# Tiles of a chunked recurrence moved from VectorE to GpSimd, a second pair's keys projected early, and eight weight units requested earlier

## The chip, the cores and the metric

The kernel runs on the 8 cores of one Trainium2 chip. The metric is the device time of the slowest core, in microseconds (us); lower is better. Every core works on its own 64 of the 512 positions, recomputes what the recurrence needs of the positions before, and exchanges nothing with the others. The queue names are those of the profile: PE is TensorE, DVE VectorE, ACT ScalarE, POOL GpSimd, SP SyncE.

## The reference

One layer of a hybrid block with width 2048, in float32:

```
mod = silu(c) @ w_mod + b_mod                    # six rows: shift, scale, gate, twice
h = rms_norm(x, g_pre_mix) * (1 + scale) + shift
p = h @ w_in                                     # r, k, v, low-rank inputs, latents of queries and keys
y_rwkv: k, v, r shifted in time; decay w, rate a by low-rank projections
  kk = normalised(k * k_k);  k = k * (1 + (a - 1) * k_a)
  state = state * w - (state . kk) (kk * a) + v k ;  y = state . r     # 16 heads of 64
  group norm, bonus, gate
y_mla: latent attention over chunks of 64, 8 heads
x = x + gate * rms_norm(concat(y_rwkv, y_mla) @ w_out, g_post_mix)
u = h2 @ w_ffn_up; causal convolution of width 3; gelu(gate) * val @ w_ffn_down; norm, gate, add
```

## The kernel before

**First part.** The 16 blocks of h (128 features x 512 positions) come one at a time: VectorE sums two rows of the modulation (`sum_mod`, L798, each a 1 MB load), ScalarE makes the block (L614), VectorE masks it (L804), and TensorE multiplies it in float32 by a piece of the input projection's weights (896 KB: the own positions' columns, L1107, and four column blocks of 128 over all positions, L1111, into banks 7, 0, 1, 2: the low-rank inputs and keys and values of pair 0). The same block is split into a rounded part `h_hi` and a remainder `h_lo`.

**Stages of products.** Keys and values of the other pairs are projected by `product` (L1134), each 128x512, three for each block of h: weights rounded x `h_hi`, rounded x `h_lo`, weight remainder x `h_hi`. A unit of weights (512 KB) serves 24 products: ScalarE rounds it (L605), GpSimd takes the remainder (L581). Stage f makes keys (units 0, 1) and values (units 2, 3) of pair f, the eighth the latents; 96 products in all. Stage 1 runs alone behind the first part, with the preparation of pair 0 between its products.

**Pairs.** Eight pairs of heads follow, `pair(p)`. TensorE's order is written out by hand: the products of the scores of the tiles A, B, K and R (`Ac`, `Bc`, `Kc`, `R`), the triangular solve in five levels (`begin`, `finish`), turns of tiles, the chain over chunks; the gaps between are filled (`fill`) with products of stage p+2. The next pair q = p+1 is prepared beside it: VectorE makes `normed_keys` (kk), `kept_keys`, `learned` (the rate times kk, from the tanh), and the tiles (`a_tile`, `k_tile`, `b_tile`, `r_tile`); ScalarE the tanh of the rate (`iclr_tanh`, L656 and L658), the exponents (L665 to L672) and the evacuations of the solve (`level`, L720, and `turned`, L725). VectorE sums 8 rows of the modulation in each pair. GpSimd makes four remainders in each pair, in the order of units.

**Last period.** In the last pair (p = 7) nothing is prepared; the gaps hold the queries' 16 products in float32 on own positions (`h_own`, made by GpSimd behind the last B tile; L1130), with eight units of 512 KB. SP's queue holds, in this order, the last loads of modulation rows, each waiting for a summed row (L507), the last two query units (L493), then a wait for all 96 rows, and the loads of `w_q` (3 MB, L568) and `w_k` (1 MB, L569), which lie where the modulation rows were.

**Behind it.** The attention stage starts with `w_q` (L1544), later reads `w_k` (L1578) and, between its blocks, multiplies by the output projection. Those weights and all of the feed-forward part's come as a stream of 148 units of 1 MB through 19 slots: eight lie over `h_hi` and `h_lo`, three over the ring of weight units, the others in the work area (`load_stream`, L1412). A unit's load waits until the unit that held its slot has been used. The feed-forward part reads up-projection units (L1917, L1923) and down-projection units (L1844).

## Time and profile before

| what | us |
|---|---|
| median of 3 runs | 1136.26 (1134.61 to 1161.22) |
| the profiled execution's own time | 1135.97 |
| its span on the slowest core (core 5) | 1134.2 |
| spans of the 8 cores | 1118.0 to 1134.2 |
| TensorE busy, core 5 | 1025.1 (90%) |
| VectorE busy | 540.9 (48%) |
| ScalarE busy | 306.2 (27%) |
| GpSimd busy | 109.3 (10%) |

The profiled execution's time is that of its slowest core with what lies around its span. Times in timelines count from the span's start, on core 5 where nothing else is said. TensorE's matmuls are pipelined and their ends modelled, so its busy share is no measure of how full it is; a share of the 16 DMA engines near 1 means that transfers stand in line. Matrix products in float32 leave two records each.

### The profile page before, as it was taken

What the parts mean: (1) busy time and instruction counts of PE and PEld (TensorE: products, weight loads), DVE (VectorE), ACT (ScalarE), POOL (GpSimd) and SP (SyncE); (2) the same over time, 40 slices, a digit from 0 to 9 for tenths busy, and PEclk for the clock granted to TensorE, in tenths of its full rate; (3) what the DMA queues carried; (4) which work ended last, traced back from release to release, by engine and by line L of the source; (5) the groups of instructions that cost most, each with busy time, mean ns of one, the idle gap of its engine ahead of it and who ended that gap; (6) DMA issues with size and microseconds to landing.
All of it is one profiled execution on the core that took longest, in us unless ns stands there. A gap on an engine that the chain in (4) does not pass through costs nothing. (4 is left out here: it accounts for less than half of the span.)

```text
span 1134.2 us, 22107 instructions; the slowest of 8 cores (1118.0 to 1134.2 us)
## 1 busy us (share of the span) xinstructions
PE 1025.1 (90%) x9854; PEld 542.9 (48%) x9854; DVE 540.9 (48%) x875; ACT 306.2 (27%) x596; POOL 109.3 (10%) x53
## 2 busy tenths in 40 slices
PE   4578779999999999899997899979999999999995
PEld 1234336777777776676774474433222222222221
DVE  6666674877878786568688461020111111111002
ACT  3311115434344434243432231111211111111102
POOL 0311102212122120111120000000000000000000
PEclk9889889999999999799999899999999999999998
DMA  9999995347465656445438799998999999999996
GB/s 286 324 323 342 345 342 186 143 178 244 171 212 194 241 184 206 163 166 199 170 135 334 234 339 365 324 354 291 315 342 344 338 340 344 335 341 345 338 341 246
DMA packets 47512, 310.91 MB, mean 274 GB/s; under 512 B 5300, under 2 KB 5300, under 8 KB 15160
## 3 DMA queue, kind: packets, MB, share of 16 engines
q1 hardware_dynamic: 46552, 306.86, 78.5%
q10 hardware_dynamic: 864, 2.62, 0.7%
q8 instruction: 78, 1.28, 0.4%
q14 instruction: 18, 0.15, 0.1%
HBM read 308.41 MB, written 1.05 MB: 273 GB/s over the span
## 5 line engine op out<-in xcount | busy, mean ns | idle before, releaser
L798 DVE CUSTOM_DVE_ANT_0 work<-work,vec 128x2048 f32<-128x2048 f32 x96 | 242.5, 2531 | 43.0 <-DMA work<-in_w_mod 42.9
L1134 PE MATMUL bank<-h_hi,w_parts 128*128 128x512 f32 x512 | 187.9, 431 | 1.8 <-DVE z L785 1.8
L2072 DVE SCALAR_TENSOR_TENSOR ff_conved<-ff_ut,vec,ff_conved 128x64 f32<-128x64 f32 x88 | 24.5, 278 | 302.6 <-ACT ff_conved L2000 302.1
L581 POOL TENSOR_TENSOR w_parts<-w_raw,w_parts 128x1024 fp32r<-128x1024 f32 x32 | 80.8, 2525 | 355.7 <-ACT w_parts L605 355.7
L1134 PEld LDWEIGHTS bank<-h_hi,w_parts 128*128 128x128 f32 x512 | 95.3, 193 | 26.1 <-issue 9.7
L1134 PE MATMUL bank<-h_lo,w_parts 128*128 128x512 f32 x256 | 107.4, 420 | 0.0
L1107 PE MATMUL bank<-piece,work 128*128 128x320 f32 x128 | 50.3, 549 | 38.8 <-DVE work L804 38.8
L1917 PE MATMUL bank<-stream_h,ff_h 128*64 128x512 f32 x328 | 79.3, 604 | 1.7 <-DMA stream_h<-in_w_up 1.6
L1984 ACT ACTIVATE ff_u<-bank 128x512 f32<-128x512 f32 x11 | 6.6, 598 | 246.6 <-PE bank L1923 246.6
L1917 PE MATMUL bank<-work,ff_h 128*64 128x512 f32 x264 | 63.8, 604 | 1.0 <-DMA work<-in_w_up 1.0
L1111 PE MATMUL bank<-work,piece 128*128 128x512 f32 x128 | 60.8, 620 | 0.0
L1107 PEld LDWEIGHTS bank<-piece,work 128*128 128x128 f32 x128 | 28.9, 236 | 62.6 <-DVE work L804 40.3
L1134 PEld LDWEIGHTS bank<-h_lo,w_parts 128*128 128x128 f32 x256 | 49.4, 193 | 11.8 <-issue 3.1
L972 DVE TENSOR_TENSOR z<-bank,con 128x512 f32<-128x512 f32 x40 | 27.7, 692 | 47.9 <-PE bank L1087 47.9
L725 ACT ACTIVATE work<-bank 128x512 f32<-128x512 f32 x40 | 23.9, 599 | 92.3 <-PE bank L1237 72.9
L1917 PEld LDWEIGHTS bank<-stream_h,ff_h 128*64 128x64 f32 x328 | 20.2, 136 | 58.1 <-issue 50.3
L1844 PE MATMUL bank<-work,ff_hid 128*64 128x512 f32 x176 | 41.1, 601 | 4.7 <-DMA work<-in_w_down 3.1
L614 ACT ACTIVATE work<-z,mod,gs 128x512 f32<-128x512 f32 x16 | 13.0, 814 | 115.4 <-DVE gs L928 111.2
L1079 PEld LDWEIGHTS bank<-z 64*64 64x64 f32 x1792 | 32.4, 142 | 24.5 <-issue 15.3
L1923 PE MATMUL bank<-stream_h,ff_h 128*32 128x512 f32 x328 | 43.7, 605 | 0.0
L1079 PE MATMUL bank<-z 64*64 64x64 f32 x1792 | 39.2, 232 | 3.2 <-ACT z L720 3.2
L1111 PEld LDWEIGHTS bank<-work,piece 128*128 128x128 f32 x128 | 26.5, 207 | 28.7 <-issue 27.0
(318 smaller groups left out, 1452.8 us busy)
## 6 DMA issues: line engine op xcount, KB each, us to landing
work<-in_w_mod SPq DMA_DIRECT2D x96, 1024.0 KB, 7.7
stream_h<-in_w_up SPq DMA_DIRECT2D x41, 1024.0 KB, 24.1
work<-in_w_up SPq DMA_DIRECT2D x33, 1024.0 KB, 19.9
work<-in_w_down SPq DMA_DIRECT2D x22, 1024.0 KB, 30.0
w_raw<-in_w_in SPq DMA_DIRECT2D x32, 512.0 KB, 6.3
stream_h<-in_w_down SPq DMA_DIRECT2D x15, 1024.0 KB, 24.9
piece<-in_pieces SPq DMA_DIRECT2D x16, 896.0 KB, 11.8
stream_ring<-in_w_up SPq DMA_DIRECT2D x14, 1024.0 KB, 24.1
```

What stands on the lines that cost most here:

```text
L581: pool.tensor_tensor(m["w_lo"][:, u % 2, :], m["w_raw"][:, u % 2, :], m["w_hi"][:, u % 2, :].bitcast(F32), ALU.subtract).then_inc(s["lo_re ...
L725: act.activation(dst, chunks(b_even), ACT.Copy).then_inc(s["tre"], 1)
L798: dve.tensor_tensor_reduce(buf[:, u % MSLOTS, :], buf[:, u % MSLOTS, :], silu[:], 1.0, vec(m, "b_mod", c), ALU.mult, ALU.add, accum_out=m[ ...
L972: dve.tensor_tensor(crossed(tq), blocks(r_step), on_all(f"m{LEVELS[l]}"), ALU.mult).then_inc(s["t"], 1)
L1079: mm = pe.matmul(out_, lhsT[HALF[h], c, :], rhs[HALF[h], c, :], start=start, stop=start or c >= NCH - 2)
L1107: pe.matmul(bank[3 + j][:, 0:OCOLS], h[:, OWN], w[:, j * OCOLS:(j + 1) * OCOLS], start=n == 0, stop=n == KD - 1)
L1111: mm = pe.matmul(b[:], w[:, at_:at_ + P], h, start=n == 0, stop=n == KD - 1)
L1134: mm = pe.matmul((b_k if j < 2 else b_v)[:], w[:, u % 2, i * P:(i + 1) * P], h[:, k_, :], start=k_ == 0 and n % 3 == 0, stop=k_ == KD - 1 ...
L1844: mm = pe.matmul(bank[c // 2][HALF[c % 2], :], lhs, unit(n)[:, cols(c)], start=first, stop=last)
L1917: pe.matmul(bank[U[g % 2]][HALF[v], :], h2[:, 2 * i + par, HALO:N], unit(n)[:, cols(2 * par + v)], start=i == 0 and par == 0, stop=i == UP ...
L1923: mm = pe.matmul(bank[UH[g % 2]][QUARTER[c], :], h2[:, 2 * i + c // 2, 0:QT], unit(n)[:, cols(c)], start=i == 0, stop=i == UPU - 1)
L2072: dve.scalar_tensor_tensor(out=conved[:, v, j % 4, :], in0=ut[:, v, j % 4, HALO - 1:N - 1], scalar=conv(n, 4 * v + 1), in1=conved[:, v, j ...
```

## The change

1. The pieces of the first part get a fifth column block: keys of pair 1, into bank 6. Stage 1's two key units and their 48 products go; `keys(1)` reads bank 6, and TensorE waits for it ahead of pair 0. In stage 1 values and latents are shifted in another order, and the preparation of pair 0 stands between fewer products.
2. The tiles A and B are made by GpSimd, between its remainders. There they are plain products without a scalar, so the sign of A goes into the scale of the keys (`minus_kk`) and the half of B into a new activation of ScalarE (`a_half`), behind the tanh; `learned` becomes a plain product. New waits keep the sources of A and B until GpSimd has read them.
3. SP issues the first eight units of the stream (over `h_hi` and `h_lo`) behind the last query unit and ahead of the wait for the last modulation row, so ahead of `w_q` and `w_k`.

The diff, cut to its changed lines (left out: room in memory for `minus_kk`, names, a memset):

```diff
@@ -39,7 +39,7 @@
...
 OWN_COLS = 10 * P
-PIECE = OWN_COLS + 4 * P
+PIECE = OWN_COLS + 5 * P
@@ -205,6 +205,7 @@
...
         m["rest_ka"], at = mem.put("rest_ka", [P, NPAIR], F32, at)
+        m["minus_kk"], at = mem.put("minus_kk", [P, NPAIR], F32, at)
@@ -320,7 +321,7 @@
...
 Q_UNITS = KD // 2
-UNITS_IN = 4 * KV_STAGES + Q_UNITS
+UNITS_IN = 4 * KV_STAGES - 2 + Q_UNITS
@@ -414,7 +415,7 @@
...
         IN_OWN = slice(OWN0 - Q0, QB)
-        OCOLS = OWN_COLS // 4
+        OCOLS = (slice(0, T), slice(T, 2 * T), slice(2 * T, OWN_COLS))
@@ -461,7 +462,8 @@
         def stage_unit(f, j):
-            return 4 * (f - 1) + j
+            return 4 * (f - 1) + j - 2
@@ -537,12 +539,10 @@
...
                     sp.dma_start(d["tables"], tables[:]).then_inc(s["kept"], 16)
-            for j in range(2):
+            for j in range(2, 4):
...
-            for j in range(2, 4):
-                load_unit(stage_unit(1, j))
@@ -564,6 +564,11 @@
...
                 load_q(j)
+            sp.wait_ge(s["unit_used"], stage_unit(LAST_STAGE, 0))
+            sp.wait_ge(s["h_own"], 1)
+            for n in range(H_SLOTS):
+                load_stream(sp, m, d, n)
@@ -586,10 +591,45 @@
...
                 scale(n)
-            for u in range(stage_unit(LAST_STAGE, 0)):
+            def a_tile(q):
+                pool.wait_ge(s["e_ex"], q + 1)
+                pool.wait_ge(s["first_one"], 1)
+                pool.wait_ge(s["kk"], q + 1)
+                if q:
+                    pool.wait_ge(s["tr"], 5 * (q - 1) + 2)
+                pool.tensor_tensor(Ac, chunks(kk), chunks(t1), ALU.mult).then_inc(s["ac"], 1)
+            def b_tile(q):
+                pool.wait_ge(s["b"], q + 1)
+                pool.wait_ge(s["e_inv"], q + 1)
+                if q:
+                    pool.wait_ge(s["tr"], 5 * (q - 1) + 4)
+                pool.tensor_tensor(Bc, chunks(a), chunks(L), ALU.mult).then_inc(s["bc"], 1)
+            for u in range(2):
...
+            a_tile(0)
+            b_tile(0)
+            for u in range(2, 4):
+                remainder(u)
+            for p in range(NPAIR):
+                q = p + 1
+                units = [stage_unit(f, j) for f, j in ((p + 2, 2), (p + 2, 3), (p + 3, 0), (p + 3, 1)) if f < LAST_STAGE]
+                if units:
+                    remainder(units.pop(0))
+                if q < NPAIR:
+                    a_tile(q)
+                if units:
+                    remainder(units.pop(0))
+                if q < NPAIR:
+                    b_tile(q)
+                for u in units:
+                    remainder(u)
...
+            pool.wait_ge(s["kc"], NPAIR)
@@ -634,7 +674,7 @@
             def squared_keys(q):
-                act.wait_ge(s["kv"], 2 * q + 1)
+                act.wait_ge(s["kv"], 2 * q + 1 if q else 2)
@@ -657,11 +697,15 @@
...
                    .then_inc(s["t2"], 1)
+                act.wait_ge(s["t2"], q + 1)
+                act.activation(a, a, ACT.Identity, scale=-0.5, bias=m["eps"][:, 3:4]).then_inc(s["a_half"], 1)
...
+                    act.wait_ge(s["ac"], q)
+                    act.wait_ge(s["bc"], q)
@@ -691,11 +735,11 @@
...
             rounded(KD - 1)
-            round_unit(stage_unit(1, 0))
+            round_unit(stage_unit(1, 2))
...
-            for n in range(4):
-                act.activation(own[:, n * OCOLS:(n + 1) * OCOLS], bank[3 + n][:, 0:OCOLS], ACT.Copy).then_inc(s["own"], 1)
-            round_unit(stage_unit(1, 1))
+            for n, of in enumerate(OCOLS):
+                act.activation(own[:, of], bank[3 + n][:, 0:of.stop - of.start], ACT.Copy).then_inc(s["own"], 1)
+            round_unit(stage_unit(1, 3))
@@ -703,13 +747,12 @@
...
             decay_tanh(0)
-            round_unit(stage_unit(1, 2))
...
-            for f, j in ((1, 3), (2, 0), (2, 1)):
-                round_unit(stage_unit(f, j))
+            for j in range(2):
+                round_unit(stage_unit(2, j))
@@ -819,7 +862,7 @@
...
                 elif f < KV_STAGES:
-                    shifted(k, b_k[:], 8 + f, "kv")
+                    shifted(k, (b_k, bank[6])[f][:], 8 + f, "kv")
@@ -852,11 +895,16 @@
...
                 dve.wait_ge(s["sw"], q + 1)
+                if q:
+                    dve.wait_ge(s["bc"], q)
...
-                dve.scalar_tensor_tensor(out=kk, in0=k, scalar=vec(m, "k_k", q), in1=b_odd[:], op0=ALU.mult,
+                if q:
+                    dve.wait_ge(s["ac"], q)
+                dve.scalar_tensor_tensor(out=kk, in0=k, scalar=m["minus_kk"][:, q:q + 1], in1=b_odd[:], op0=ALU.mult,
@@ -873,15 +921,8 @@
             def learned(q):
-                dve.scalar_tensor_tensor(out=a, in0=a, scalar=1.0, in1=kk, op0=ALU.add, op1=ALU.mult).then_inc(s["b"], 1)
-            def a_tile(q):
-                dve.wait_ge(s["e_ex"], q + 1)
-                dve.wait_ge(s["first_one"], 1)
-                if q:
-                    dve.wait_ge(s["tr"], 5 * (q - 1) + 2)
-                dve.scalar_tensor_tensor(out=Ac, in0=chunks(kk), scalar=-1.0, in1=chunks(t1), op0=ALU.mult,
-                                         op1=ALU.mult).then_inc(s["ac"], 1)
+                dve.wait_ge(s["a_half"], q + 1)
+                dve.tensor_tensor(a, a, kk, ALU.mult).then_inc(s["b"], 1)
@@ -889,13 +930,6 @@
...
                 dve.tensor_tensor(Kc, chunks(k), chunks(L), ALU.mult).then_inc(s["kc"], 1)
-            def b_tile(q):
-                dve.wait_ge(s["b"], q + 1)
-                if q:
-                    dve.wait_ge(s["tr"], 5 * (q - 1) + 4)
-                dve.scalar_tensor_tensor(out=Bc, in0=chunks(a), scalar=0.5, in1=chunks(L), op0=ALU.mult,
-                                         op1=ALU.mult).then_inc(s["bc"], 1)
@@ -915,7 +950,9 @@
...
             dve.tensor_scalar(m["rest_ka"][:], vec_k_a, -0.5, 1.0, ALU.mult, ALU.add).then_inc(s["silu"], 1)
-            dve.wait_ge(s["silu"], 3)
+            dve.tensor_scalar(m["minus_kk"][:], m["vec"][:, VEC["k_k"]:VEC["k_k"] + NPAIR], -1.0, None,
+                              ALU.mult).then_inc(s["silu"], 1)
+            dve.wait_ge(s["silu"], 4)
@@ -935,13 +972,14 @@
...
             dve.wait_ge(s["kept"], 16)
+            dve.wait_ge(s["block_used"], KD)
+            shifted(lat2[:], bank[7][:], 26, "lat")
+            values(0)
+            shifted(lat3[:], bank[0][:], 27, "lat")
...
-            shifted(lat2[:], bank[7][:], 26, "lat")
-            shifted(lat3[:], bank[0][:], 27, "lat")
...
-            values(0)
@@ -951,12 +989,10 @@
...
             learned(0)
-            a_tile(0)
...
-            b_tile(0)
+            keys(1)
...
-            keys(1)
@@ -1016,7 +1052,6 @@
...
                     learned(q)
-                    a_tile(q)
@@ -1032,7 +1067,6 @@
...
                 if ahead:
-                    b_tile(q)
@@ -1103,10 +1137,10 @@
...
                 w, h = m["piece"][slot], tmp[:, n % 4, :]
-                for j in range(4):
-                    pe.matmul(bank[3 + j][:, 0:OCOLS], h[:, OWN], w[:, j * OCOLS:(j + 1) * OCOLS], start=n == 0,
+                for j, of in enumerate(OCOLS):
+                    pe.matmul(bank[3 + j][:, 0:of.stop - of.start], h[:, OWN], w[:, of], start=n == 0,
...
-                for j, b in enumerate((b_odd, b_even, b_k, b_v)):
+                for j, b in enumerate((b_odd, b_even, b_k, b_v, bank[6])):
@@ -1121,7 +1155,7 @@
...
                 if f < LAST_STAGE and x % (2 * UNIT_PRODUCTS) == 0:
-                    pe.wait_ge(s["kv"], 2 * (f - 1) + 1 + x // (2 * UNIT_PRODUCTS))
+                    pe.wait_ge(s["kv"], 2 * (f - 1) + 1 + x // (2 * UNIT_PRODUCTS) if f > 1 else 1)
@@ -1184,33 +1218,35 @@
...
             pe.wait_ge(s["h_lo"], KD)
-            for x in range(6):
+            for x in range(48, 54):
...
-            pe.wait_ge(s["own"], 4)
+            pe.wait_ge(s["own"], 3)
...
-            for x in range(6, 24):
+            for x in range(54, 58):
...
-            for x in range(24, 36):
+            for x in range(58, 64):
...
-            for x in range(36, 44):
+            for x in range(64, 70):
...
-            for x in range(44, 56):
+            for x in range(70, 76):
...
-            for x in range(56, 72):
+            for x in range(76, 86):
...
-            for x in range(72, STAGE_PRODUCTS):
+            for x in range(86, STAGE_PRODUCTS):
...
+            pe.wait_ge(s["kv"], 3)
@@ -1508,7 +1544,7 @@
...
             sp.dma_start(wv[:], d["w_v"]).then_inc(s["loaded_v"], 16)
-            for n in range(AT_WQ):
+            for n in range(H_SLOTS, AT_WQ):
@@ -2130,10 +2166,10 @@
...
     pieces = np.concatenate([w[:, :1024], w[:, lo[2]:lo[3]], w[:, lo[0]:lo[1]], rope_lo, w[:, lo[1]:lo[2]], rope_hi,
-                             w[:, 1024:1024 + P], w[:, 2048:2048 + P]], 1).reshape(KD, P, PIECE)
+                             w[:, 1024:1024 + P], w[:, 2048:2048 + P], w[:, 1024 + P:1024 + 2 * P]], 1).reshape(KD, P, PIECE)
...
-        parts += [w[:, g * 1024 + p * P:g * 1024 + (p + 1) * P] for g in range(1, 3)]
+        parts += [w[:, g * 1024 + p * P:g * 1024 + (p + 1) * P] for g in range(1 if p > 1 else 2, 3)]
```

## Rows read from the trace of the kernel before

**Rows 1.** Span and granted clock by core (us, share of full speed).
```profile
core 0: 1120.0 us, clock 0.966
...
core 5: 1134.2 us, clock 0.959
```

**Rows 2.** The page's 40 slices: busy tenths of the DMA engines.
```profile
DMA  9999995347465656445438799998999999999996
```

**Rows 3.** Windows, core 5: length, busy us per engine, PEclk, DMA share, GB/s.
```profile
210.09:594.60 384.51, 370.31 (x6014) 276.01 (x6013) 287.53 (x390) 154.33 (x277) 73.15 (x28) 0.96 0.53 187
...
769.80:1125.10 355.30, 346.29 (x1893) 95.29 (x1892) 41.71 (x190) 56.30 (x150) 0.00 (x0) 1.00 0.98 335
```

**Rows 4.** Timeline of PE, first part's end and stage 1: start, us, instruction.
```profile
177.15 3.60 PE L1111 MATMUL bank<-work,piece 128*128 128x512 f32 x8
...
204.31 0.48 PE L1134 MATMUL bank<-h_hi,w_parts 128*128 128x512 f32 x1
...
210.09 1.16 PE L1079 MATMUL bank<-z 64*64 64x64 f32 x64
```

**Rows 5.** Timeline of DVE, same stretch.
```profile
180.88 0.75 DVE L783 TENSOR_SCALAR z<-bank,omm 128x512 f32<-128x512 f32 x1 [5.60 <-PE bank L1111]
...
203.73 0.29 DVE L871 SCALAR_TENSOR_TENSOR work<-work,vec,z 128x66 f32<-128x66 f32 x1
```

**Rows 6.** Timeline of ACT, same stretch.
```profile
190.08 1.05 ACT L605 ACTIVATE w_parts<-w_raw 128x1024 fp32r<-128x1024 f32 x1
...
197.41 0.82 ACT L658 ACTIVATE z<-z,rest_ka,half 128x512 f32<-128x512 f32 x1
...
198.38 0.61 ACT L668 ACTIVATE z<-z 128x504 f32<-128x504 f32 x1
```

**Rows 7.** GpSimd products of tile z: ns min/median/max, first and last start.
```profile
L576 POOL TENSOR_TENSOR z<-z,work x16: 1260/1269/3207, 38.4 to 138.7; 128x512 f32<-128x512 f32 x16
```

**Rows 8.** Timeline of GpSimd, one remainder of two successive pairs.
```profile
281.70 2.39 POOL L581 TENSOR_TENSOR w_parts<-w_raw,w_parts 128x1024 fp32r<-128x1024 f32 x1 [15.79 <-ACT w_parts L605]
...
333.82 2.39 POOL L581 TENSOR_TENSOR w_parts<-w_raw,w_parts 128x1024 fp32r<-128x1024 f32 x1 [15.80 <-ACT w_parts L605]
```

**Rows 9.** Timeline of PE, two waits in the pairs (idle before, releaser).
```profile
226.62 0.69 PE L1079 MATMUL bank<-z 64*64 64x64 f32 x32 [0.45 <-ACT z L720]
...
470.31 0.36 PE L1064 MATMUL bank<-work,con 64*64 64x64 f32 x1 [3.15 <-issue]
```

**Rows 10.** Timeline of DVE, a short product beside a GpSimd remainder.
```profile
574.66 1.90 DVE L871 SCALAR_TENSOR_TENSOR work<-work,vec,z 128x66 f32<-128x66 f32 x1
```

**Rows 11.** Timeline of SP's DMA issues in the last period.
```profile
624.25 0.90 SPq L493 DMA_DIRECT2D q_raw<-in_w_in  x2
...
638.72 0.33 SPq L568 DMA_DIRECT2D work<-in_w_q  x1
...
639.09 1.42 SPq L569 DMA_DIRECT2D work<-in_w_k  x1
```

**Rows 12.** DMA issues: KB each, median us from issue to landing.
```profile
work<-in_w_q SPq DMA_DIRECT2D x1, 3072.0 KB, 12.1
...
work<-in_w_k SPq DMA_DIRECT2D x1, 1024.0 KB, 15.9
```

**Rows 13.** Windows of core 5, columns as in rows 3.
```profile
632.60:638.60 6.00, 6.00 (x45) 2.60 (x44) 6.00 (x6) 1.26 (x4) 0.00 (x0) 1.00 0.06 23
...
770.00:775.00 5.00, 5.00 (x32) 1.09 (x28) 0.48 (x3) 1.55 (x6) 0.00 (x0) 1.00 0.33 51
...
850.00:900.00 50.00, 50.00 (x276) 14.64 (x276) 7.48 (x34) 9.37 (x26) 0.00 (x0) 1.00 1.00 341
```

**Rows 14.** Timeline of PE in the attention stage.
```profile
649.47 3.71 PE L1533 MATMUL bank<-z,con 128*128 128x512 f32 x4
...
655.00 7.36 PE L1544 MATMUL bank<-z,work 128*128 128x66 f32 x64
...
676.12 1.88 PE L1588 MATMUL bank<-z,work 128*128 128x512 f32 x4
```

7 lines of the change are left out of this document (4 added, 3 removed).

## The prediction

> **What bounds the kernel now.** I read the cores first: core 5 is the slowest, and it lies 14 us behind core 0 [rows 1]. The page's slices of DMA share come next: the first part (to about 181 us) and everything from about 640 us on sit at nine tenths or more, the stretch between at about a half [rows 2]. The windows by stage say what to make of that [rows 3]. In the paired stages TensorE is busy for 370.3 of 384.5 us while DMA engines are half idle: there TensorE is the bound, VectorE (287.5 us) isn't. In the feed-forward part TensorE is busy for 346.3 of 355.3 us and the DMA engines for 0.98 of it, so both are near their end. That part is the one in which an early stream could pay, so its start has to be looked at closely: in the first 5 us after 770 us the DMA engines are busy for 0.33 only [rows 13]. All 19 slots are then full or about to be, and the next transfer waits until TensorE gives back a slot. From there on the end follows TensorE's arrival at the feed-forward part, not the time at which the stream began. Last, the order of SP's queue around 624 to 640 us [rows 11].
>
> **1. First part: 64 KB more in each piece.** Sixteen pieces of 64 KB are 1.05 MB; at the saturated rate of 341 GB/s [rows 13] that is 3.1 us, and this stretch is saturated [rows 2]. TensorE gets two more records of 128x512 for each piece, at 3.60/8 = 0.45 us [rows 4]; 14 of the 16 lie under the wait for data, the last two pieces run back to back behind the last data, so 2 x 0.9 = 1.8 us stand on the path. The first part ends 4.9 us later.
>
> **2. Stage 1: 48 products and two units less.** From the first part's end (VectorE's first shift starts at 180.88, [rows 5]) to the first pair (210.09, [rows 4]) are 29.2 us. 24 products run from 204.31 to 210.09, 0.24 us each [rows 4], so 48 are worth 11.4 us and TensorE alone would need 17.8. Then the chain of pair 0's preparation is late next: shifts, tanh, norms, exponents, then the tiles. Before, its exponents start at 198.38, 17.5 us in [rows 6]. Of what stands ahead of them a rounding goes (1.05 us, [rows 6]) and some 1 us in which the chain stood behind products, and the new halving comes in (0.75 us, the step between the starts of such an activation and the next, [rows 6]): 197.1. Behind them lie the second product of the keys, a tile by GpSimd, a short product, the rates, B by GpSimd, K and R: 0.7 + 0.3 + 0.7 + 1.27 + 0.7 + 0.2 = 3.9 us with hand-overs of some 0.5, where 1.27 is GpSimd's 128x512 product [rows 7], 0.3 the short one [rows 5]. Pair 0 then starts 20.7 us in, and values now stand ahead of the first product, where keys stood, which costs nothing further. I take 21.0: 8.2 us gained; the bounds are 11.4 (TensorE's work alone) and 3 (should every hand-over behind the exponents be queued behind GpSimd's two remainders). With part 1: **-3.3 us**, between -6.5 and +2.
>
> **3. The pairs: A and B to GpSimd, one activation more.** VectorE loses two products in each of seven pairs. It isn't the bound, and A, B, K and R were ready long before TensorE asked for them, so this is worth nothing. The two GpSimd products (2 x 1.27 us) stand between remainders; GpSimd is busy for 73 of 384 us [rows 3]. The cost comes from ScalarE: the halving of the rates follows the tanh in the same stretch of its queue in which it turns the second level of the triangular solve, and at that very place TensorE waits for it already, 0.45 us in each pair [rows 9]. TensorE's queue is in order and full everywhere else, so what comes on top isn't regained: 7 x 0.7 = **+4.9 us**; 0 if the activation hid behind something, 5.7 if it takes the full 0.82 us [rows 6]. Behind it in ScalarE's queue the next rounding has microseconds to spare.
>
> **4. Last period: eight units ahead of the query weights.** What SP issues is queries' last two units at 624.25, then nothing until the last modulation row is summed (638.72), then w_q and w_k [rows 11]. Between, the DMA engines run dry: a share of 0.06 from 632.6 to 638.6 [rows 13]. The change puts eight units (8.39 MB) into this gap, but the gap holds 6.0 x 341 = 2 MB of them. The rest stands ahead of w_q. That one queue serves in the order of issue shows in w_q and w_k: issued 0.4 us apart, w_q (3 MB) lands after 12.1 us, w_k (1 MB) after 15.9, 3.8 us behind it and not before it [rows 12]. So: free at 632.6, eight units 24.6 us, w_q (3.15 MB) 9.2 us, landed at 666.4 instead of 650.8. The first product that reads it starts at 655.00, right behind its forerunner [rows 14]. TensorE waits **11.4 us**. It then restarts at 1.2 GHz: after the wait before this stage a four-record group took 3.71 us where the same group takes 1.88 at 2.4 GHz [rows 14], and such a restart costs some 2.6 us. w_k has room (it follows 3.1 us behind, and is read 14 us after w_q). What the head start buys: units are never waited for in the attention stage, and at the feed-forward part's start the slots are full already, so nothing; rather, the DMA engines stand idle a little earlier, up to 3 us of work that is missing at the end; I take 1. Sum of the part: **+15.0 us**, bounds 0 and +18.
>
> By the Trainium skill's page "DMA: Bandwidth & Descriptors" (Queues, rings and completion order) each DMA engine goes round robin between queues that have work. ScalarE's queue issues the rotary tables (512 KB) while w_q would stand in SP's; by that rule w_q would land 1.5 us later still and the sum would be 1.5 us more. No row shows it, and I leave it out.
>
> **Sum.** The profiled execution took 1135.97 us with a span of 1134.2; the median of the runs is 1136.26, so the same. 1135.97 - 3.3 + 4.9 + 15.0 = 1152.6; I say **1152 us**, 1.4% slower. A measurement of this kernel tells about 2% from no change.
>
> **Rivals.**
> (A) w_q isn't held up: if its transfer is served beside the units, or DMA engines move much more than 341 GB/s there, it lands in TensorE's shadow (4 us of room). Then 1135.97 - 3.3 + 4.9 = 1138. Against it: w_k behind w_q.
> (B) Faster: the head start pays. The mechanism is the transfer that ends last: if the slots are not full as the feed-forward part begins, each microsecond of the dry gap that is filled (6.0) moves the last landing forward; with w_q in time and the activation hidden, 1135.97 - 3.3 - 6.0 = 1127. It decides from the point at which DMA share in the first 5 us of the feed-forward part is near 1; it was 0.33.
> (C) Slower still: VectorE and GpSimd hold each other up. A product of 66 columns on VectorE takes 1.90 us beside a remainder [rows 10], 0.29 without [rows 5]: a VectorE operation with two SBUF inputs waits till GpSimd's ends. Two more GpSimd products in each pair can hold VectorE 1.27 us each; if one of the two falls on the step that TensorE waits for in the solve, 7 x 1.27 = 8.9 us on top: 1161. Against: A falls beside a modulation sum that has room, B into a wait of VectorE's. The Trainium skill has the same rule ("GPSIMD Engine Reference", Key points: contention with VectorE instructions with two SBUF inputs), and the trace agrees; it advises VectorE for such products.
> (D) Core 5 carries waits that are not the change's: three times TensorE stopped without a releaser, 3.15 us in one case [rows 9], and its seven pairs and what follows took 384.5 us where seven undisturbed ones, 52.12 us apart [rows 8], take 364.8. If they go elsewhere, 1152 becomes 1145. This is within the forecast's own range.
>
> **Chances.** Forecast 0.50 (its own range 1143 to 1160), A 0.17, B 0.13, C 0.14, and 0.06 for what I haven't thought of, half on each side. The range takes in B and C but for their outer parts: 1126 to 1163. Faster by over 2% (under 1113.5): 0.04. Slower by over 2% (above 1159): 0.20, most of C and the forecast's upper end. Within: 0.76.
>
> **What would show it.** Step 1: the first part ends near 185.7 on core 5. Step 2: the first pair starts 21 us behind it. Step 3: TensorE's wait for the second level's turn is 1.1 to 1.2 us, not 0.45, and pairs come 52.8 us apart. Step 4: w_q lands some 27 us after its issue, TensorE waits 10 us or more ahead of the first product of queries with the clock at half after it, and the DMA share is low for the first 5 us or more of the feed-forward part. Wrong it would be if w_q landed before TensorE asked, or if the feed-forward part became shorter than 364 us.

## The result, and the profile after

The changed kernel took **1168.9 us** (median of 4 runs), the kernel before, on the same chip, 1135.4 us. The ratio is 1.029, with a 95% interval of 1.024 to 1.033: slower, by some 33 us. One of the four runs (1254.3 us) had one die at a lower clock and is left out of the ratio; the median of the other three is 1167.7 us. The forecast was 1152 us with a range of 1126 to 1163; the result lies above the range.

The spans of the slowest and of the fastest core, which answer to [rows 1]. The whole distribution moved, not one core: the median of the eight spans went from 1124.7 to 1159.7 us.

```profile
core 1: 1165.8 us, clock 0.954
...
core 6: 1152.2 us, clock 0.945
```

The 40 slices of the page (of core 1, the slowest): granted clock and DMA share. Beside [rows 2] look at the slices 23 and 24 (641 to 700 us): the granted clock is at 0.7 in both, and from the second of them on the DMA engines stand at 6, 5 and 6 tenths, where they were at 9 without a break.

```profile
PEclk9889998998999999999999779998999999999999
DMA  9999996356465646556369965698999999999996
```

To see where the time went I cut each of the eight cores at the same marks: the first shift by VectorE behind the last piece (end of the first part), the first product of each pair that reads R (L1313 here, L1277 before; it stands 1.0 us behind the pair's first product, 1.7 us where TensorE runs at 1.2 GHz), the first attention product, the first product that reads w_q, the first product of the feed-forward part. Medians over the eight cores, in us (they don't add up to the spans to the last tenth, being medians):

| stretch | before | after | difference | forecast |
|---|---|---|---|---|
| first part | 180.3 | 188.1 | +7.8 | +4.9 |
| stage 1 | 30.2 | 25.9 | -4.3 | -8.2 |
| seven pairs | 367.5 | 376.6 | +9.1 | +4.9 |
| last period | 53.4 | 53.8 | +0.4 | 0 |
| first attention product to first w_q product | 7.5 | 20.4 | +12.9 | +11.4 |
| from there to the feed-forward part | 113.7 | 123.1 | +9.4 | +2.6 |
| feed-forward part | 369.1 | 371.1 | +2.0 | +1.0 |

No stretch has the other sign, and every one is worse than forecast, by 0.4 to 6.8 us. The rows follow, all of core 1.

**The wait for w_q.** SP issues the eight units at 623.84 and w_q at 640.64, while [rows 11] had w_q behind an empty queue:

```profile
622.20 1.54 SPq L495 DMA_DIRECT2D q_raw<-in_w_in  x2
623.84 4.99 SPq L1448 DMA_DIRECT2D stream_h<-in_w_out  x8
640.64 0.33 SPq L573 DMA_DIRECT2D work<-in_w_q  x1
```

The landings (KB, us from issue) beside [rows 12]: 28.3 us for w_q instead of 12.1.

```profile
work<-in_w_q SPq DMA_DIRECT2D x1, 3072.0 KB, 28.3
work<-in_w_k SPq DMA_DIRECT2D x1, 1024.0 KB, 31.7
```

TensorE in the attention stage, beside [rows 14]. The first w_q product waits 12.96 us, and then 64 products take 13.92 us that took 7.36 before; the next two groups take 2.07 and 5.29 us (1.11 and 3.95 in the kernel with w_q first, below).

```profile
650.97 3.16 PE L1569 MATMUL bank<-z,con 128*128 128x512 f32 x4
...
668.97 13.92 PE L1580 MATMUL bank<-z,work 128*128 128x66 f32 x64 [12.96 <-DMA work<-in_w_q]
682.68 2.07 PE L1585 MATMUL bank<-z,con 128*128 128x264 f32 x4
684.68 5.29 PE L1591 MATMUL bank<-z,work 128*64 128x66 f32 x64
```

Windows of the same core (length, busy us by engine, PEclk, DMA share, GB/s): for ten microseconds behind the wait the granted clock is 0.50, which is 1.2 GHz, and in the ten behind those the DMA engines are busy for 0.17 of the time only.

```profile
670.00:680.00 10.00, 10.00 (x49) 10.00 (x48) 0.00 (x0) 0.39 (x1) 0.00 (x0) 0.50 1.00 365
680.00:690.00 10.00, 10.00 (x83) 9.05 (x83) 3.45 (x1) 1.74 (x4) 0.00 (x0) 0.62 0.17 71
```

**Stage 1.** The last piece's ten records and VectorE's first shift, beside [rows 4] and [rows 5]:

```profile
182.14 4.45 PE L1145 MATMUL bank<-work,piece 128*128 128x512 f32 x10
```

```profile
186.74 0.75 DVE L826 TENSOR_SCALAR work<-bank,omm 128x512 f32<-128x512 f32 x1 [6.79 <-PE bank L1145]
...
205.69 1.20 DVE L919 SCALAR_TENSOR_TENSOR work<-work,vec,z 128x66 f32<-128x66 f32 x1
...
209.64 2.00 DVE L934 TENSOR_TENSOR work<-work 128x66 f32<-128x66 f32 x1
```

GpSimd beside it: A, B, and then two remainders in a row.

```profile
205.36 1.44 POOL L601 TENSOR_TENSOR z<-z 128x512 f32<-128x512 f32 x1 [13.99 <-ACT z L712]
...
207.56 1.68 POOL L609 TENSOR_TENSOR z<-z 128x512 f32<-128x512 f32 x1 [0.76 <-DVE z L925]
...
209.21 4.68 POOL L586 TENSOR_TENSOR w_parts<-w_raw,w_parts 128x1024 fp32r<-128x1024 f32 x2
```

What TensorE waits for at the start of pair 0 is L934, r_tile: 66 columns, 0.22 us in most pairs, here 2.00 us beside the remainders, and queued behind the two passes of the second keys.

**The pairs.** TensorE at the start of pair 0; at the turn of the second level, which answers to [rows 9]; and in pair 1:

```profile
211.79 1.16 PE L1113 MATMUL bank<-z 64*64 64x64 f32 x64 [2.06 <-DVE work L934]
...
230.66 0.69 PE L1113 MATMUL bank<-z 64*64 64x64 f32 x32 [1.21 <-ACT z L763]
...
270.61 0.68 PE L1113 MATMUL bank<-z 64*64 64x64 f32 x29
273.94 0.33 PE L1113 MATMUL bank<-z 64*64 64x64 f32 x3 [2.64 <-issue]
```

The wait at the turn went from 0.45 to 1.21 us, as forecast. Pair 0 took 54.6 us here and not 52.8, and pair 1 took 58.9: within one run of 32 like products TensorE stops for 2.64 us, with no releaser shown, and then runs at about half clock. The two windows show DMA engines full around the stop and the clock after it:

```profile
268.00:274.00 6.00, 3.36 (x41) 2.12 (x41) 3.54 (x9) 1.44 (x3) 2.04 (x1) 1.00 1.01 255
274.00:280.00 6.00, 6.00 (x56) 5.51 (x57) 2.77 (x6) 0.82 (x2) 0.00 (x0) 0.55 0.49 175
```

Open after this comparison: how much of the attention stage's loss is the order of the queue and what sizes the slow stretch; what the first part's 7.8 us are; what holds stage 1; whether the pairs lose to the halving, to GpSimd, or to something that isn't the change's.

### The profile page after: what moved, and what is told of

Read it like the earlier page. It is cut to its first block and busy times, and to the rows that moved or that the text cites. A ratio compares the mean times of both kernels' runs of the same rounds, so it can differ in the third digit from the quotient of the medians.

```text
span 1165.8 us, 22042 instructions; the slowest of 8 cores (1152.2 to 1165.8 us)
## 1 busy us (share of the span) xinstructions
PE 1036.5 (89%) x9806; PEld 539.3 (46%) x9806; DVE 530.9 (46%) x861; ACT 309.5 (27%) x601; POOL 125.7 (11%) x67
## 5 line engine op out<-in xcount | busy, mean ns | idle before, releaser
L841 DVE CUSTOM_DVE_ANT_0 work<-work,vec 128x2048 f32<-128x2048 f32 x96 | 239.7, 2503 | 48.3 <-DMA work<-in_w_mod 48.3
L1168 PE MATMUL bank<-h_hi,w_parts 128*128 128x512 f32 x480 | 177.0, 433 | 3.3 <-DVE work L828 3.3
L586 POOL TENSOR_TENSOR w_parts<-w_raw,w_parts 128x1024 fp32r<-128x1024 f32 x30 | 74.7, 2492 | 292.3 <-ACT w_parts L645 292.3
L1168 PEld LDWEIGHTS bank<-h_hi,w_parts 128*128 128x128 f32 x480 | 89.8, 194 | 27.1 <-issue 11.2
L1168 PE MATMUL bank<-h_lo,w_parts 128*128 128x512 f32 x240 | 101.8, 424 | 0.0
L1141 PE MATMUL bank<-piece,work 128*128 128x512 f32 (+1 forms) x96 | 48.0, 646 | 35.0 <-DVE work L847 35.0
L1145 PE MATMUL bank<-work,piece 128*128 128x512 f32 x160 | 72.7, 602 | 0.0
L1168 PEld LDWEIGHTS bank<-h_lo,w_parts 128*128 128x128 f32 x240 | 46.7, 195 | 12.1 <-issue 4.1
L1141 PEld LDWEIGHTS bank<-piece,work 128*128 128x128 f32 x96 | 20.4, 226 | 68.5 <-DVE work L847 37.1
L1113 PE MATMUL bank<-z 64*64 64x64 f32 x1792 | 37.4, 223 | 13.2 <-ACT z L763 8.5
L1145 PEld LDWEIGHTS bank<-work,piece 128*128 128x128 f32 x160 | 31.4, 196 | 32.6 <-issue 31.5
```

The lines of the kernel that those rows point to most:

```text
L586: pool.tensor_tensor(m["w_lo"][:, u % 2, :], m["w_raw"][:, u % 2, :], m["w_hi"][:, u % 2, :].bitcast(F32), ALU.subtract).then_inc(s["lo_re ...
L841: dve.tensor_tensor_reduce(buf[:, u % MSLOTS, :], buf[:, u % MSLOTS, :], silu[:], 1.0, vec(m, "b_mod", c), ALU.mult, ALU.add, accum_out=m[ ...
L1113: mm = pe.matmul(out_, lhsT[HALF[h], c, :], rhs[HALF[h], c, :], start=start, stop=start or c >= NCH - 2)
L1141: pe.matmul(bank[3 + j][:, 0:of.stop - of.start], h[:, OWN], w[:, of], start=n == 0, stop=n == KD - 1)
L1145: mm = pe.matmul(b[:], w[:, at_:at_ + P], h, start=n == 0, stop=n == KD - 1)
L1168: mm = pe.matmul((b_k if j < 2 else b_v)[:], w[:, u % 2, i * P:(i + 1) * P], h[:, k_, :], start=k_ == 0 and n % 3 == 0, stop=k_ == KD - 1 ...
```

## The experiments

Each edit is against the changed kernel if nothing else is said. Ratios are to the kernel before, run on the same chip. "Median core" is the median of the eight spans of the profiled run.

### w_q ahead of all units

```diff
-            sp.wait_ge(s["unit_used"], stage_unit(LAST_STAGE, 0))
-            sp.wait_ge(s["h_own"], 1)
-            for n in range(H_SLOTS):
-                load_stream(sp, m, d, n)
             sp.wait_ge(s["mod_summed"], MODS)
...
-            for n in range(H_SLOTS, AT_WQ):
+            for n in range(0, AT_WQ):
```

> The changed kernel with its last part undone: all eight stream units over h are issued behind w_q and w_k again, and the first two parts (second keys in the first part; GpSimd makes A and B) stay. Theory 1 (the prefetch holds w_q and the clock that is lost behind that wait costs far more than the 2.6 us of the forecast): on core 1 the stretch from the first attention product to the first w_q product falls from 20.4 to the 7.5 us of the kernel before, the stretch from there to the feed-forward from 123.1 to about 114, and the run is about 22 to 24 us shorter than the changed kernel, 1145 us. Theory 2 (only the wait itself is the prefetch's; the slower w_q stretch is a consequence of other traffic or of the whole chip running at a lower clock): the first stretch falls by 12.9 us, the second by no more than 3, 1153 to 1156 us. Theory 3 (the prefetch gives a good part back in the feed-forward, so that undoing it costs there): the feed-forward is more than 3 us longer than in the changed kernel.

Measured: 1145.4 us, ratio 1.006 (1.002 to 1.011). First attention product to first w_q product 7.5 us, from there to the feed-forward part 114.5 (123.1 in the changed kernel), feed-forward part 371.4. Theory 1. The wait is gone on all eight cores, and with it the slow stretch; rows of core 1 as above:

```profile
659.33 7.36 PE L1575 MATMUL bank<-z,work 128*128 128x66 f32 x64
666.52 1.11 PE L1580 MATMUL bank<-z,con 128*128 128x264 f32 x4
667.56 3.95 PE L1586 MATMUL bank<-z,work 128*64 128x66 f32 x64
```

The three groups alone are 13.92 + 2.07 + 5.29 - 7.36 - 1.11 - 3.95 = 8.9 us: nothing else in the second stretch got longer (123.1 - 114.5 = 8.6 us in the medians). So the last part costs 12.9 + 8.6 = 21.5 us, and buys nothing in the feed-forward part: it takes 371.4 us with the eight units behind w_q and 371.1 with them ahead.

### Four units, and six, ahead of w_q

```diff
-            for n in range(H_SLOTS):
+            for n in range(4):        (and 6)
...
-            for n in range(H_SLOTS, AT_WQ):
+            for n in range(4, AT_WQ): (and 6)
```

> The changed kernel with four stream units ahead of w_q instead of eight; the other four stand behind w_q and w_k. Half the bytes ahead: w_q lands about 12 us earlier than with eight. Theory 1 (the cost is the wait for w_q, and the slow w_q stretch hangs on the length of that wait): the wait of TensorE for w_q is 0 to 2 us instead of 13, the w_q products run at the granted clock of the kernel before, and the run is 19 to 23 us shorter than the changed kernel, within 2 us of the kernel with none ahead. Theory 2 (units that land during the last period hurt by themselves, by contention with it or by a later w_k): the run stays 5 us or more above the kernel with none ahead.

> The changed kernel with six stream units ahead of w_q instead of eight. Four units made TensorE wait no more than 0 to 4 us (first attention product to first w_q product 7.8 us in the median core, 10.5 us on core 6), eight made it 20 us. Two units more are 2 MB, at 345 GB/s 6.1 us: that stretch becomes 14 us on most cores. Theory 1 (what follows a wait is a stretch at 1.2 GHz of fixed length, whatever the length of the wait: core 6 with four units waited for 3.8 us and its next stretch was 122.9 us as with eight): the stretch from the first w_q product to the feed-forward is 121 to 124 us on every core that waited; the run is 5 to 7 us shorter than the changed kernel, 1162 us. Theory 2 (the loss grows with the wait): the stretch is 117 to 119 us and the run 1156 to 1158 us.

Measured: four units 1147.9 us, ratio 1.010 (1.006 to 1.014); six units 1155.2 us, ratio 1.022 (1.020 to 1.023). With four, seven cores wait 0 to 1.1 us; core 6 waits longer:

```profile
636.78 1.97 PE L1565 MATMUL bank<-z,con 128*128 128x66 f32 x8 [3.12 <-ACT z L1671]
...
647.27 13.58 PE L1580 MATMUL bank<-z,work 128*128 128x66 f32 x64 [3.75 <-DMA work<-in_w_q]
660.64 2.07 PE L1585 MATMUL bank<-z,con 128*128 128x264 f32 x4
662.64 4.92 PE L1591 MATMUL bank<-z,work 128*64 128x66 f32 x64
```

A wait of 3.75 us gives the same 13.58, 2.07 and 4.92 us as one of 12.96. The next core with four units, 0.97 us late, pays nothing:

```profile
642.99 7.36 PE L1580 MATMUL bank<-z,work 128*128 128x66 f32 x64 [0.97 <-DMA work<-in_w_q]
650.19 1.11 PE L1585 MATMUL bank<-z,con 128*128 128x264 f32 x4
651.23 3.95 PE L1591 MATMUL bank<-z,work 128*64 128x66 f32 x64
```

Over all 15 profiled kernels of this case, eight cores each, the stretch from the first w_q product to the feed-forward part falls in two groups with nothing between: 112.2 to 115.2 us in the 63 core profiles where TensorE waited 0 to 1.1 us for w_q, 120.0 to 124.9 us in the 57 where it waited 3.8 to 17.6 us. No wait between 1.1 and 3.8 us occurred. Theory 1 for the six units: the loss is a step and not a slope. Theory 1 for the four holds on seven of eight cores as to the wait; core 6 contradicts its second half, that the slow stretch hangs on the length of the wait, and the run is 2.5 us above the one with none ahead, where 2 was the bound. With six, the cores waited 4.5 to 9.0 us, the stretch ahead was 14.4 us as expected and the one behind it 122.8. The run came out 7 us shorter than its 1162; 3.8 us of this lie in stretches that the edit doesn't touch (first part 186.5 us, stage 1 25.1, last period 52.4), and the kernel before was some 3 us shorter on this chip, too.

### w_q and w_k in ScalarE's queue

```diff
-            sp.dma_start(wq[:], d["w_q"]).then_inc(m["loaded_q"], 16)
-            sp.dma_start(wk[:], d["w_k"]).then_inc(m["loaded_k"], 16)
...
             for p in range(NPAIR):
                 pair(p)                                      # ScalarE
+            act.wait_ge(s["mod_summed"], MODS)
+            act.dma_start(wq[:], d["w_q"]).then_inc(m["loaded_q"], 16)
+            act.dma_start(wk[:], d["w_k"]).then_inc(m["loaded_k"], 16)
```

> The changed kernel with its eight units ahead, but w_q and w_k are issued from ScalarE's DMA queue (behind its last pair, on the same wait for the last modulation sum), so that they don't stand behind the units in SP's. Theory 1 (the two queues share the DMA engines, as the Trainium skill says in its page on DMA bandwidth and descriptors, section Queues, rings and completion order: round robin among queues that have work): w_q takes half of the rate from 641 us on while units are still under way, 3.15 MB at 172 GB/s are 18 us, so it lands near 659 instead of 669 us in the changed kernel, and TensorE's wait is 3 us instead of 13. The stretch behind it is still at 1.2 GHz, so the run is 9 to 10 us shorter than the changed kernel, 1159 us. Theory 2 (the DMA engines serve in the order of issue whatever the queue): w_q lands as in the changed kernel, 669 us, and the run is the same. Theory 3 (the new queue is served first): it lands 12 us behind its issue, as in the kernel before, TensorE doesn't wait, and the run is 20 us shorter, 1148 us.

Measured: 1155.0 us, ratio 1.023 (1.019 to 1.028). TensorE waits 4.3 to 6.0 us instead of 11.9 to 15.9. On core 1 w_q is issued at 636.86 into ScalarE's queue, while the units issued from 618.89 on and, behind them in SP's queue, w_v and three further units are under way; it lands after 18.2 us:

```profile
work<-in_w_q ACTq DMA_DIRECT2D x1, 3072.0 KB, 18.2
```

```profile
655.15 13.92 PE L1581 MATMUL bank<-z,work 128*128 128x66 f32 x64 [4.53 <-DMA work<-in_w_q]
```

Neither 12 to 13 us as when alone nor 28 as when queued: half of 345 GB/s for 3.15 MB gives 18.2. Theory 1. The two queues share the engines, which is also what the Trainium skill states ("DMA: Bandwidth & Descriptors", Queues, rings and completion order). Half is the mean only: from issue to landing ScalarE's queue (w_q, w_k and then the tables) moved 3.48 MB and SP's 2.71, but its share of the engines' time was 0.26 from 638 to 642 us and 0.84 in the four after. The same sharing fits the wait in the changed kernel: 12.9 us more, not 11.4. There the 0.52 MB of rotary tables in ScalarE's queue moved between 648.3 and 658.3 us on core 1, before w_q had landed; 0.52 MB at 345 GB/s are the 1.5 us that the forecast had named and left out. No run takes the tables away. The step behind the wait is unchanged (122.8 us), so a shorter wait that is still a wait saves only its own length.

### A and B back to VectorE

The diff is the change's middle part in reverse: a_tile and b_tile are VectorE's scalar_tensor_tensor again, the halving goes, GpSimd runs its remainders in one row.

> The changed kernel with its middle part undone: VectorE makes A and B as before, no halving by ScalarE, GpSimd runs its remainders in one row; the other two parts stay. Theory 1 (halving ahead of level 1 is what makes a steady pair 52.8 instead of 52.1 us, and GpSimd's queue adds a stall of pair 0): the seven pairs fall from 376.6 to 368 us, stage 1 gets shorter by 1 to 2 us as r_tile no longer stands behind two remainders sharing the port, the run is 8 to 11 us shorter than the changed kernel, 1158 to 1161 us. Theory 2 (the pairs are longer for another reason, such as the second stage's units landing later or a TensorE that runs at half clock behind a shorter first part): the pairs fall by no more than 3 us and the run is within 4 us of the changed kernel. Rival C of the forecast (VectorE and GpSimd hold each other) says that VectorE's own busy time in a pair falls too although it gets two more operations.

Measured: 1158.1 us, ratio 1.018 (1.009 to 1.027). Seven pairs 367.5 us in the median core, which is the value of the kernel before to the tenth; stage 1 27.1 us (25.9); so with the middle part the pairs' whole +9.1 us goes. Theory 1 for the pairs; for stage 1 it is wrong: it doesn't get shorter without GpSimd's A and B. Of the 1.2 us that it is longer, 0.4 lie ahead of pair 0's first product (25.4 us behind the first part, 25.0 in the changed kernel); the others come from TensorE running the 64 products behind it at the lower clock. Every pair 1 is between 52.1 and 53.2 us. The last period got 0.2 us longer here; over all kernels it is 53.4 to 56.2 us in the median core where VectorE makes A and B in the pairs and 50.8 to 53.8 us where GpSimd does.

### The halving behind level 1

On the kernel with w_q first:

```diff
                 act.activation(t2, a, ACT.Identity, ...)
-                act.wait_ge(s["t2"], q + 1)
-                act.activation(a, a, ACT.Identity, scale=-0.5, ...)
...
                 level(1)
                 turned(1, AW[:, :, 0:CH])
+                if ahead:
+                    halved(q)          # for pair 0: behind exponents(0)
```

> The changed kernel with w_q first again (as in the run before) and one more edit: ScalarE halves the learned rate's tile behind level 1 of the pair before, not ahead of it; for pair 0 behind the exponents. Against the kernel with w_q first alone (steady pair 52.8 us, seven pairs 378.6 us, 1145.4 us): Theory 1 (the 0.7 us in a steady pair are the halving in front of the copy that TensorE waits for): a steady pair takes 52.1 us, the seven pairs 4 to 5 us less, the run 1140 us. Theory 2 (GpSimd's later A and B set the pair): the steady pair stays at 52.8 us. Theory 3 (the odd stalls in pairs 1 and 3, which the changed kernel has and the one with A and B on VectorE has not, come from GpSimd's remainders standing behind A and B in its queue): they stay, and the pairs are still 3 us or more over 367.5.

Measured: 1133.5 us, ratio 1.0015 (0.9995 to 1.0035), where w_q first alone had 1.006. The wait is back at the 0.45 us of [rows 9], two successive pairs of core 5, 52.08 us apart:

```profile
278.73 0.69 PE L1113 MATMUL bank<-z 64*64 64x64 f32 x32 [0.46 <-ACT z L761]
...
330.81 0.69 PE L1113 MATMUL bank<-z 64*64 64x64 f32 x32 [0.45 <-ACT z L761]
```

Steady pairs 52.8 to 52.1 us: Theory 1, 7 x 0.7 = 4.9 us as in the forecast. The seven pairs take 370.1 us, 8.5 less; what goes beyond the 4.9 lies mostly in pair 1, whose stop varies from profile to profile. Theory 3 in part: pair 1 still takes 58.2 us on core 0 and 56.1 on core 7, and its stop is there, but the pairs are 2.6 us over 367.5, not 3 or more:

| pair 1 of the eight cores, us | lowest | median | highest |
|---|---|---|---|
| before | 52.1 | 52.1 | 52.1 |
| changed | 52.8 | 56.4 | 59.1 |
| A and B on VectorE | 52.1 | 52.1 | 53.2 |
| w_q first, halving later | 52.1 | 52.9 | 58.2 |

### r_tile ahead of the second keys

On the kernel with w_q first:

```diff
             k_tile(0)
-            keys(1)
             r_tile(0)
+            keys(1)
```

> The changed kernel with w_q first again and one more edit: in the stage before pair 0 VectorE makes r_tile ahead of the second keys' three passes, not behind them. Against the kernel with w_q first alone (that stage 25.9 us, pair 0 54.5 us on most cores, 1145.4 us): Theory 1 (r_tile is what TensorE waits for there, 2.06 us, as it runs for 2.00 us beside GpSimd's two remainders where it takes 0.21 us alone; and the wait leaves TensorE at 1.2 GHz in pair 0): the stage is 1.5 to 2 us shorter and pair 0 takes 52.8 us, in total 3 to 4 us less, 1142 us. Theory 2 (the second keys are then what TensorE waits for, or GpSimd's remainder delays the keys instead): the stage is no more than 0.5 us shorter.

Measured: 1139.5 us, ratio 1.006 (1.003 to 1.008). Stage 1 takes 23.8 us (25.9), and pair 0 takes 52.8 us on all eight cores, where it was 54.5 on three of them (on five in the changed kernel). Theory 1 for the stage, and part of Theory 2: what is late next are the second keys, by 1.1 us. In the time of the whole run the 3 to 4 us don't show: the ratio is that of w_q first alone, 1.006, and the two intervals allow either.

```profile
211.87 1.16 PE L1108 MATMUL bank<-z 64*64 64x64 f32 x64 [1.10 <-DVE z L823]
```

### No second keys in the first part

The first part of the change in reverse: four products a piece, pieces of 14 blocks of columns, the second pair's keys in stage 1.

> The changed kernel with its first part undone: pieces of 14 blocks of columns instead of 15, four products a piece, the second pair's keys made in stage 1 as before; the other two parts stay. Theory 1 (the load alone sets the first part): the first part is 5 to 8 us shorter, stage 1 is 4 to 8 us longer, so the run is within 3 us of the changed kernel. Theory 2 (the first part is set by TensorE at a lowered clock on the slower cores, so a fifth product costs more than the bytes): the first part is 8 us shorter on the cores whose granted clock is low and 5 us on the others, stage 1 is 4 us longer, and the run is 3 to 5 us shorter than the changed kernel. Theory 3 (the pairs got longer through this part): the seven pairs go back to 367.5 us and the run is 9 us shorter or more.

Measured: ratio 1.028 (1.019 to 1.037), the changed kernel's own. First part 182.3 us (5.8 shorter), stage 1 30.1 us (4.2 longer), pairs 374.5 (2.1 shorter). Theory 1. Of the 7.8 us by which the changed kernel's first part is longer, 5.8 go with the edit; the remaining 2.0 stand between two kernels with the same first part (182.3 and 180.3), each profiled once. So large is the spread of single profiles: the eleven kernels that have the changed kernel's first part lie between 186.0 and 188.1 us.

### The load alone, the product alone

Both on the kernel without second keys in the first part:

```diff
-PIECE = OWN_COLS + 4 * P
+PIECE = OWN_COLS + 5 * P           (load alone: 64 KB more, read by nobody)
```

```diff
-                for j, b in enumerate((b_odd, b_even, b_k, b_v)):
-                    at_ = OWN_COLS + j * P
+                for j, b in enumerate((b_odd, b_even, b_k, b_v, bank[6])):
+                    at_ = OWN_COLS + min(j, 3) * P     (product alone)
```

> The changed kernel without the first part's fifth product (second keys in stage 1 again), but with pieces of 15 blocks of columns: the 64 KB more a piece are transferred and nobody reads them. Beside it stands the kernel with pieces of 14 blocks (first part 182.3 us, stage 1 30.1 us) and the changed kernel (188.1 us). Theory 1 (the load is what lengthens the first part, 8 times 64 KB at the rate the first part already has): the first part is 3 to 4 us longer than 182.3, 185.5 to 186 us; stage 1 stays 30.1. Theory 2 (TensorE is what lengthens it): the first part stays within 1 us of 182.3.

> The changed kernel without the second keys in the first part, pieces of 14 blocks of columns, but TensorE still makes a fifth product of each piece, of columns that are already there, into a bank that nobody reads. Theory 1 (the load sets the first part and TensorE adds only its tail behind the last piece): the first part is 1 to 2 us longer than the 182.3 us without the product. Theory 2 (TensorE, at the clock that it is granted there, is nearly as late as the load): 3 us or more on all cores. Both together with the kernel with the wider pieces alone must give the 5.8 us by which the changed kernel's first part is longer; a sum well over 5.8 says that the one hides behind the other.

Measured: first part 186.3 us with the load alone (+4.0), 183.6 us with the product alone (+1.3); together 5.3 of the 5.8 (ratios 1.0265, 1.022 to 1.031, and 1.027, 1.020 to 1.033). Theory 1 both times: the forecast's two terms, 3.1 and 1.8, in the right places. Against a spread of some 2 us the load's 4.0 is clear and the product's 1.3 is not. The product shows within the traces: from VectorE's mask of the last block to the end of the first part pass 7.0 us in the kernel before and in the one without second keys, and 8.7 us with the product alone, 1.7 us more.

### What is left of the change when mended

Three combinations. The first keeps the second keys alone, with r_tile early, w_q first, A and B by VectorE. The second is the whole change with the three mends. The third is the second with

```diff
             a_tile(0)                                  # GpSimd, pair 0 alone
             b_tile(0)
...
+                    a_tile(q)                          # VectorE, behind learned(q)
...
+                    b_tile(q)                          # VectorE, ahead of r_tile(q)
```

> Of the change only its first part stays (second keys in the first part), with r_tile ahead of the second keys on VectorE; A and B are VectorE's again, and w_q stands ahead of all units. Theory 1 (the first part pays back as much as it costs once r_tile is out of the way): first part 187, stage 1 24 us, together 211 against the 210.5 of the kernel before; pairs 367.5; the run is within 0.3% of the kernel before. Theory 2 (rival: part 1 still costs, through A and K made by VectorE ahead of pair 0): stage 1 is 25 us or more and the run 2 us or more slower than before.

> The whole change with its three mends: w_q ahead of the units, the halving behind level 1, r_tile ahead of the second keys. Theory 1 (the three mends add up, 22 to 24, 5 to 8 and 4 us of the changed kernel's 33 to 37): 186.9 + 23.8 + 368 to 370 + 52 + 7.3 + 114.5 + 369.5, 1122 to 1125 us in the median core, 1130 us for the slowest; the run is between 0.5% faster and 0.3% slower than the kernel before. Theory 2 (the stalls in pair 1 and pair 3 of unknown releaser stay, as GpSimd still makes A and B): the seven pairs are 2 us or more over the 367.5 of the kernel before, and the kernel is no faster than before.

> All three mends (w_q ahead of the units, the halving behind level 1, r_tile ahead of the second keys), and GpSimd makes A and B for pair 0 alone, where VectorE is late; in the seven pairs behind it VectorE makes them, from the same halved tiles. With all mended and GpSimd making all of them the first part and stage 1 took 209.8 us and the seven pairs 368.0 in the median core, with pair 1 at 54.2 and up to 58.3 us (a stall of no shown releaser with the DMA engines full, and 1.2 GHz behind it). Theory 1 (that stall comes with GpSimd's products in the queue ahead of its remainders, since no kernel in which VectorE made A and B had pair 1 above 53.2): pair 1 takes 52.1 to 53 us on every core, the seven pairs 367 us, the median core 1123 us, the run 1 to 4 us shorter than with all mended and within 0.3% of the kernel before, on the faster side. Theory 2 (the stall hangs on the moment at which TensorE passes there, which the shorter stage 1 sets): pair 1 stays above 54 us on some cores, and the run is no shorter than with all mended.

| kernel | ratio | first part + stage 1 | seven pairs | last period | median core |
|---|---|---|---|---|---|
| before | 1 | 210.5 | 367.5 | 53.4 | 1124.7 |
| second keys only | 1.0045 (1.003 to 1.006) | 214.7 | 367.2 | 54.2 | 1127.8 |
| all mended | 1.0026 (1.001 to 1.005) | 209.8 | 368.0 | 52.0 | 1124.7 |
| GpSimd for pair 0 only | 1.0020 (0.999 to 1.005) | 212.3 | 365.9 | 56.2 | 1127.0 |

Second keys only: Theory 2, stage 1 takes 28.1 us. VectorE makes A and B ahead of pair 0 in a stretch in which GpSimd's remainders run, and there a 128x512 product of VectorE takes 2.90 us that takes 0.68 right behind it, and r_tile 2.36 us:

```profile
203.51 2.90 DVE L883 SCALAR_TENSOR_TENSOR z<-z 128x512 f32<-128x512 f32 x1
206.33 0.68 DVE L897 TENSOR_TENSOR z<-z 128x512 f32<-128x512 f32 x1
206.93 0.68 DVE L890 SCALAR_TENSOR_TENSOR z<-z 128x512 f32<-128x512 f32 x1
207.53 2.36 DVE L900 TENSOR_TENSOR work<-work 128x66 f32<-128x66 f32 x1
```

All mended: both theories in part. The 33 us are gone to within 0.3%, and the pairs were within 1 us of the old ones in the median core, but pair 1 still reached 58.3 us and no gain came. GpSimd for pair 0 only: Theory 1 as to pair 1, at most 53.5 us on eight cores, seven pairs 365.9 us, 2.1 shorter than with all mended; but not as to the run, which is no shorter than with all mended, nor the median core, 1127.0 us and not 1123. What it wins goes in the last period (56.2 instead of 52.0 us). There TensorE stops for 0.9 to 1.6 us ahead of its first product of queries in the kernels in which VectorE makes A and B in the pairs, and goes on 0.1 us behind the end of VectorE's copy of the latents; the rest are stops without a releaser, of which this run had more. No version beats the kernel before.

## Why the prediction was wrong

The sign and the place of each term held; the sizes didn't. Four terms were too kind, all to the same side.

1. **First part, +4.9.** Mechanism right: load and product each carry their share (4.0 and 1.3 us measured alone, 3.1 and 1.8 forecast; the product 1.7 within the traces). The edit's own 5.8 us are 0.9 over the forecast, less than the 2 us by which profiles of one and the same first part differ, and this spread can carry the other 2.0 as well.

2. **Stage 1, -8.2.** Only 4.3 came. This step failed in its list of what follows the exponents: r_tile was taken at 0.2 us (its like took 0.29 in [rows 5]), though [rows 10] had a 66-column product at 1.90 us beside a remainder; and VectorE's two passes for the second keys (1.5 us), which the change put ahead of r_tile, weren't in the list. Measured: L934 2.00 us, with TensorE waiting 2.06. Moving r_tile gave 2.1 us back. The same wait left TensorE at 1.2 GHz in pair 0, 1.7 us, which no term held.

3. **Pairs, +4.9.** The halving's 0.7 us a pair was right to the tenth (52.12 to 52.83, and back with the halving moved). That A and B on GpSimd are worth nothing was wrong: they come with the stop in pair 1, up to 2.9 us and a slow stretch behind it, on five of eight cores. Rival C, VectorE and GpSimd holding each other, had the contention right and the place wrong: no wait in the solve grew by it, but r_tile ahead of pair 0 did. The moved products aren't to blame for that: with A and B on VectorE r_tile took 2.36 us beside a remainder, too.

4. **Last period, +15.0.** The wait was right: +12.9 against 11.4, and the 1.5 between them fit the sharing with the other queue that the forecast named and left out. The head start bought nothing, as argued, and the 1 us of work missing at the end doesn't show either: the feed-forward part stays at 371.4 us with the units behind w_q, and kernels with the same such part lie between 369.1 and 372.6. **The failing step is the restart at 1.2 GHz, 2.6 us: it cost 9.4**, of which 8.6 go when w_q stands first, the largest single error. The 2.6 were taken from the stretch behind a wait ahead of this stage (3.54 us on core 5), where a four-record group took 3.71 us and the groups from 655.00 on were fast again [rows 14]; the rows shown carry 1.83 of the 2.6, and the 1.88 us beside them is another line's group of the same shape. The same kind of wait, a few microseconds on, kept the clock low through all of the 64 products of w_q, the four behind them and a part of the next 64. What was copied from one place to the other was a duration; what could be carried over was only the level.

Rival A (w_q not held) and B (the head start pays) are refuted by the wait on every core and by a feed-forward part of 371 us, not under 364. Rival D can't carry much: core 5's waits, up to 3.15 us each, were followed by others of their kind, now on five cores; why 1152 should become 1145 by it, its own rows (384.5 and 364.8 us) don't say.

The terms with their measured sizes, 7.8 - 4.3 + 9.1 + 0.4 + 12.9 + 9.4 + 2.0 = 37.3 us, stand beside a difference of 35.0 us in the median core and 33.5 us in the timed runs, in whose slowest core of before [rows 1] some of this was lost already. Two readings of the forecast were off without consequence: w_k landed 4.2 us behind w_q (650.8 and 655.0), not 3.8, and 48 products at the 0.241 us of [rows 4] are 11.6 us, not 11.4.

**The stop in pair 1.** It is there, for over 1 us, in 32 of the 64 core profiles of the eight kernels that have both GpSimd's A and B in the pairs and the second keys in the first part, and in one of the 32 of before and the three kernels in which VectorE makes A and B there (1.1 us). The engines' timelines name no releaser, but the DMA queues do. Beside the loads (q1) there is a queue q8 of kind "instruction": 77 transfers of 16 KB in the changed kernel. The tenth falls into the stop on core 1; it starts at 271.45 and lands at 272.35 us, and TensorE goes on at 273.94. DMA queues from 271.3 to 272.6:

```profile
q1 hardware_dynamic: 56, 0.38, 102.9%
q8 instruction: 1, 0.02, 4.3%
```

In those 64 core profiles TensorE stops ahead of one and the same record, the 1352nd of its matmuls, and all 44 stops over 0.3 us end 0.85 to 1.6 us behind the landing of this transfer. Their length follows its start. Where it starts up to 2.0 us into pair 1 there is none (20 profiles); at 2.1 us the stop is 0.4 to 0.7 us, at 3.0 to 3.5 us 1.4 to 2.2, at 4.0 to 4.8 us 2.3 to 3.0. So TensorE waits there for its next instructions. In the four kernels without second keys in the first part (the kernel before is one) the tenth transfer starts 1.7 to 7.5 us ahead of pair 1 and nothing waits for it; in two of them some cores stop in pair 2 in the same way, there ahead of the 2238th record.

What makes the transfer late is shown less well. The DMA engines are full in these microseconds, and it starts late where the modulation row requested some 2.3 us ahead of pair 1 lands late too (6.6 to 7.2 us from issue where it starts within the first 0.6 us, 9.0 to 10.1 where it starts 4.0 us in or later). Why it is later with A and B on GpSimd (up to 4.8 us into the pair) than on VectorE (up to 2.4) stays open.

## What to carry to other kernels

A prefetch that stands ahead of a transfer with a reader costs twice: the wait itself, and the slow clock behind it, which here didn't shrink with the wait from 17.6 down to 3.8 us; fill a gap in a queue only up to the bytes that fit in (four units of eight were the edge here: one core in eight waited 3.75 us, and there was nothing to gain). When a stage is made shorter, a small operation that is last ahead of a wait can fall beside another engine's work, so price those few at their slowest row, not at their usual one. Place a new activation behind the copy that TensorE waits for, not in front of it: the same instruction cost 4.9 us or nothing. And where TensorE stops without a releaser, look at the queue of kind "instruction" before suspecting an engine.
